# Transformer block with attention and a state-space mixer: mixer outputs stored by group, keys loaded beside the last projections, tile 0's gate inside the attention

## The chip, the cores and the metric

The kernel runs on the 8 cores of one Trainium2 chip. Two cores share one batch element, and each runs the same program on its own half. The metric is the device time of the slowest core in microseconds. A core has TensorE (PE), VectorE (DVE), ScalarE (ACT), GpSimd (POOL) and SyncE (SP). They run their own instruction streams in order and meet through semaphores; SP and POOL issue the DMAs. SBUF is the core's working memory, and PSUM is eight banks `P[0]` to `P[7]` into which PE writes.

## The reference, cut to what matters

```python
x = x + 0.5 * swiglu(rms_norm(x), ffn1...)                 # FFN1
proj = rms_norm(x) @ w_in                                  # c_q, c_kv, k_r, u
y_mla = mla_mixer(c_q, c_kv, k_r, pos, ...)                # causal attention, 4 heads
y_ssm = s5_mixer(u, ...)                                   # the mixer:
    # state scan over the sequence -> y;  g = gelu(y)
    # y_ssm = g * sigmoid(g @ w_glu + b_glu)               # the gate
y = concat(rms_norm(y_mla), rms_norm(y_ssm))
x = x + y @ w_o
x = x + memory_cross_attention(rms_norm(x), mem, ...)      # w_xq, w_xo
x = x + 0.5 * swiglu(rms_norm(x), ffn2...)                 # FFN2
```

The batch is 4, the sequence 4096, the model width 1024, the FFN width 2752, and the memory has 256 rows.

## The kernel before

**Stages.** Each core goes through three stages. Stage A (functions `a_...`) runs FFN1 and the projections of keys, values, queries and of the mixer's input u over 8 chunks of 512 tokens, and stores them in DRAM. Stage C (`c_...`) is the attention of the core's own 2048 queries, in 160 blocks of 128 keys: four tiles `m` of 512 queries, and for each two head pairs `hp`. Stage D (`d_...`) goes over the same four tiles: gate, `wo`, cross attention, FFN2. `order_d()` sets its order: `pre_d(0)` alone first, then the FFN2 steps of tile m with `pre_d(m + 1)` spread between them.

**The attention.** In block n PE makes the score of block n+1 (two matmuls with `Ka`, mask matmuls with `tri`, `below` or `away` on the diagonal, two with `KRa`), ACT takes the exponential into `PT`, and PE multiplies it with `Va` into banks 4 and 5 and sums it in bank 6. The scores alternate between two pairs of banks, so PE is at most one block ahead of ACT.

**The mixer in the attention.** `mixer_sides()` hangs the mixer's steps on blocks. Chunk c of the mixer starts at block `CB[c]` (20, 49, 78, 107); for each of four quarters come z (PE reads `U` and `L1T`), scan, turn and two y steps, of which y(c, g) with g = 0 to 7 is the last; y(3, 7) is hung on block 136. All of them share bank 7 and are done in order. DVE copies the result of y(c, g) from bank 7 into `yev[:, g]` (lines 1660 to 1664). `yev` has one copy of the 8 groups, so the DVE work of y(c, 0) waits for the stores of chunk c-1.

**The mixer's input.** Per chunk SP loads `un` (1 MB), POOL rearranges it on chip into `ud` (L1386) and issues 16 stores to `udD` (L1390), and SP loads it back as `U` with 16 DMAs (L1355).

**SP's program in the attention, `c_sp`.** It waits for `ends_a`, a list that holds the stores of the last projections, then loads queries 0, keys 0 and 1, `un` of chunk 0, queries 1, keys 2 to 7, `rots`, L1T and U, the tables TZ and CA, and `un` of chunk 1. What follows is hung on blocks: TZ and CA of chunk c at block `CB[c] + 1`, and right behind them `store_y(c - 1)`, which waits for y(c-1, 7) and issues 64 DMAs of 16 KB (128 bytes a piece). PE, ACT and DVE also begin stage C with a wait for `ends_a`.

**Behind the attention.** All engines wait for `ends_c`: the last store of the attention's output `ymD`, the last stores of y, and the last steps on the engines. Then SP loads y of tile 0 (`load_y`, 4 DMAs of 256 KB, L1744), `ycat` rows 0 to 3 from `ymD` (L1735), the residual `xs` (L1738) and FFN2's weights; POOL loads `w_glu`, `w_o`, `w_xq` and `w_xo` (L1749 to L1752), casting f32 to bf16 on the way. The gate of tile m: ACT's GELU on `yg` (L1851), DVE's copy to `gb`, PE's 16 matmuls with `w_glu` (L1775), ACT's Tanh into `gth` (L1859), a DVE product, ACT's Square, PE's sum of squares, ACT's Ln and Exp, and DVE's four `ycat` rows (L1934). `yg` and `xqf`, `gb` and `qx`, `gsq` and `xsq` are the same memory. Then `wo` runs 8 groups of 8 matmuls (L1790), four groups ahead of the DVE additions of `xs` that free the banks.

## Time and profile before

| | |
|---|---|
| median of 3 runs | 2636.54 us (2636.41 to 2640.53) |
| the profiled execution | 2632.64 us, span 2631.1 us (slowest core, core 1) |
| spans of the eight cores | 2611.9 to 2631.1 us |
| mean granted TensorE clock of the cores | 0.913 to 0.921 |
| busy in the span | PE 2174.1 us (83%), DVE 1055.4 (40%), ACT 919.2 (35%), POOL 229.5 (9%) |
| chain that ended last | PE 61%, DVE 14%, ACT 7%, DMA 6%, SP's issue 5% |

Busy time is the sum of an engine's instructions; the idle time ahead of an instruction is given with its releaser, the event that came last before it started. The granted clock is the share of full speed (2.4 GHz) that TensorE was given; 0.50 is its lower level, 1.2 GHz. The attention stands at about 1357 to 1846 us of the span. The sums of the prediction are made against 2632.64 us, the execution whose trace was read.

### The profile page before, as it was taken

The numbers are of one execution on the slowest core, as the hardware profiler recorded it, in microseconds if no ns is written. First come the engines' busy times: TensorE is split into PE (matmuls) and PEld (weight loads), VectorE is DVE, ScalarE is ACT, GpSimd is POOL, SyncE is SP. The second block draws the span as 40 slices with busy tenths as digits, with TensorE's granted clock in tenths as the row PEclk, the third lists the DMA queues.
The fourth block names the chain that finished last, engine by engine and source line by source line (L and its number), as shares of the span: only waits on it lengthen the run. The fifth ranks groups of instructions, "written<-read, shape, count | busy, mean of one in ns | idle before, by whom it ended". The sixth has DMA issues, their size and how long they took to land.

```text
span 2631.1 us, 30293 instructions; the slowest of 8 cores (2611.9 to 2631.1 us)
## 1 busy us (share of the span) xinstructions
PE 2174.1 (83%) x10132; PEld 921.0 (35%) x10132; DVE 1055.4 (40%) x2136; ACT 919.2 (35%) x1506; POOL 229.5 (9%) x341
## 2 busy tenths in 40 slices
PE   5869998998989989999846856758165999989997
PEld 2424443443433434444312212212022434434443
DVE  2113356465574644342432634522243343343421
ACT  2403353443434433332434323325133233342310
...
GB/s 199 167 158 188 204 226 181 214 165 151 204 157 168 178 147 192 157 164 131 116 69 260 65 73 88 44 31 17 208 9 112 100 123 166 109 199 93 101 167 87
DMA packets 158920, 367.69 MB, mean 140 GB/s; under 512 B 62896, under 2 KB 78896, under 8 KB 156464
## 3 DMA queue, kind: packets, MB, share of 16 engines
...
## 4 chain that ended last, share of the span: by engine, by line
PE 61%; DVE 14%; ACT 7%; DMA 6%; SPq 5%; issue 5%; POOL 1%; DVEq 0%; ACTq 0%; POOLq 0%
PE ps L384 13%; PE ps L365 12%; PE ps L371 11%; SPq L1342 3%; PE ps L1790 2%; PE ps L592 2%; PE ps L1466 2%; PE ps L1433 2%; DMA wgu<-i_ffn_wgu 2%; DVE hs L956 2%; DVE hbf L949 1%; DMA wd<-i_ffn_wd 1%; DMA xqf<-yD 1%; PE ps L1470 1%; PE ps L1804 1%
## 5 line engine op out<-in xcount | busy, mean ns | idle before, releaser
L365 PE MATMUL ps<-hbf,wgu 128*128 128x512 bf16 x1408 | 338.8, 384 | 22.2 <-DVE act L407 7.5
L384 PE MATMUL ps<-act,wd 128*128 128x512 bf16 (+1 forms) x1408 | 326.2, 384 | 25.4 <-DMA wd<-i_ffn_wd 25.3
L371 PE MATMUL ps<-hbf,wgu 128*128 128x512 bf16 x1344 | 320.6, 382 | 0.0
L407 DVE TENSOR_TENSOR act<-ps,sil 128x512 bf16<-128x512 f32 (+1 forms) x176 | 121.5, 690 | 307.4 <-PE ps L371 173.1
L1558 ACT ACTIVATE PT<-ps 128x1024 bf16<-128x1024 f32 (+3 forms) x160 | 142.9, 895 | 269.9 <-PE ps L1445 269.8
L384 PEld LDWEIGHTS ps<-act,wd 128*128 128x128 bf16 (+1 forms) x1408 | 137.3, 99 | 213.3 <-issue 66.9
L365 PEld LDWEIGHTS ps<-hbf,wgu 128*128 128x128 bf16 x1408 | 138.7, 99 | 187.6 <-issue 34.2
L371 PEld LDWEIGHTS ps<-hbf,wgu 128*128 128x128 bf16 x1344 | 132.6, 99 | 161.8 <-issue 5.7
L365 PE MATMUL ps<-hbf_d,wgu_d 128*128 128x512 bf16 x704 | 169.7, 385 | 15.1 <-DVE hbf_d L1957 15.1
L395 ACT ACTIVATE sil<-ps 128x512 f32<-128x512 f32 (+1 forms) x176 | 104.8, 595 | 194.3 <-PE ps L365 176.8
L384 PE MATMUL ps<-act_d,wd_d 128*128 128x512 bf16 x704 | 160.1, 380 | 0.0
L371 PE MATMUL ps<-hbf_d,wgu_d 128*128 128x512 bf16 x672 | 160.1, 381 | 0.0
L407 DVE TENSOR_TENSOR act_d<-ps,sil_d 128x512 bf16<-128x512 f32 x88 | 60.8, 696 | 203.4 <-PE ps L371 163.7
L698 ACT ACTIVATE hs<-xs 128x512 bf16<-128x512 f32 x64 | 40.4, 631 | 290.2 <-DVE xs L412 290.2
L412 DVE SCALAR_TENSOR_TENSOR xs<-ps,xs 128x512 f32<-128x512 f32 x64 | 44.1, 690 | 179.8 <-PE ps L384 179.5
L1433 PE MATMUL ps<-Qa,Ka 128*128 128x512 bf16 (+3 forms) x320 | 92.2, 372 | 27.5 <-DMA Va<-VD 27.5
L365 PEld LDWEIGHTS ps<-hbf_d,wgu_d 128*128 128x128 bf16 x704 | 69.4, 99 | 101.3 <-issue 21.3
L384 PEld LDWEIGHTS ps<-act_d,wd_d 128*128 128x128 bf16 x704 | 67.6, 98 | 93.4 <-issue 17.8
L1875 ACT ACTIVATE hs_d<-xs_d 128x512 bf16<-128x512 f32 x64 | 40.4, 631 | 160.3 <-DVE xs_d L1945 160.3
L1466 PE MATMUL ps<-PT,Va 128*128 128x512 bf16 (+3 forms) x320 | 91.0, 365 | 5.9 <-ACT PT L1558 4.7
L371 PEld LDWEIGHTS ps<-hbf_d,wgu_d 128*128 128x128 bf16 x672 | 66.2, 99 | 80.9 <-issue 2.9
L1790 PE MATMUL ps<-ycat,w_o 128*128 128x512 bf16 x256 | 66.5, 412 | 27.0 <-DVE ycat L1934 27.0
...
## 6 DMA issues: line engine op xcount, KB each, us to landing
wgu<-wguB SPq DMA_DIRECT2D x116, 512.0 KB, 5.6
wgu_d<-wguB SPq DMA_DIRECT2D x84, 512.0 KB, 3.6
...
wgu<-i_ffn_wgu POOLq DMA_DIRECT2D x52, 512.0 KB, 14.3
...
xs<-i_xT SPq DMA_DIRECT2D x8, 2048.0 KB, 13.3
...
wguB<-wgu SPq DMA_DIRECT2D x21, 512.0 KB, 10.2
```

The costliest lines, as they stand in the source:

```text
L365: i = e.matmul(pg, lhsT=wt[:, k, 0:128], rhs=F["hbf"][:, k, :], start=k == 0, stop=k == 7)
L371: i = e.matmul(pu, lhsT=wt[:, k, 128:256], rhs=F["hbf"][:, k, :], start=k == 0, stop=k == 7)
L384: i = e.matmul(P[d % 4], lhsT=F["wd"][0:fs, s, f, :], rhs=F["act"][0:fs, f, :], start=f == 0, stop=f == NF - 1)
L395: e.activation(out=F["sil"][0:fs, f % 2, :], in_=P[2 * f % 4][0:fs, :], func=AF.Silu).then_inc(*ACs.up("sil", p, f))
L407: e.tensor_tensor(out=F["act"][0:fs, f, :], in0=up, in1=F["sil"][0:fs, f % 2, :], op=ALU.mult).then_inc(*DVs.up("act", p, f))
L592: i = e.matmul(b, lhsT=w_in[:, k, o:o + 128], rhs=hs[:, k, :], start=k == 0, stop=k == 7)
L956: e.scalar_tensor_tensor(out=hs[:, k, :], in0=F["xs"][c % 2][:, k, :], scalar=cst("g_mix", k), in1=F["rstd"][:, :], op0=ALU.mult, op1=ALU. ...
L1342: e.dma_start(out=yD[c, :, :, m, t, k, :].rearrange("g h j -> h g j"), in_=yev[16 * k:16 * k + 16, :, t, 32 * m:32 * m + 32]).then_inc(*dm ...
L1433: e.matmul(P[b + z][:, c0:512], lhsT=Ka[:, kb // 4, 2 * hp + z, ks], rhs=Qa[:, m % 2, 2 * hp + z, c0:512], start=True, stop=False)
L1466: e.matmul(P[4 + z][:, c0:512], lhsT=Va[:, kb, h * 128:(h + 1) * 128], rhs=PT[:, s, z, c0:512], start=i == 0, stop=i == ln - 1)
L1558: e.activation(out=PT[:, n % 4, :, c0:512], in_=PS[:, b:b + 2, c0:512], func=AF.Exp, scale=SCALE).then_inc(*ACs.up("exp", n))
L1790: i = e.matmul(b, lhsT=w_o[:, k, d * 128:(d + 1) * 128], rhs=ycat[:, k, :], start=k == 0, stop=k == 7)
```

## The change

**Early start.** The key tiles are split by chunk (`Kt[c]`, `KRt[c]`, `Vt[c]`), and the tiles of SBUF stand in another order, so that queries and keys 0 to 3 lie where nothing of the last projections is still in use. SP loads queries 0, keys 0 to 3 and queries 1 after the last `down` of FFN1. Then it waits for `ends_a` and loads `un` of chunk 0, `rots`, keys 4 and 5, L1T, U, TZ, CA, `un` of chunk 1 and keys 6 and 7. PE's stage C waits for `res(7, 7)` in place of `ends_a`, and ahead of block 0's product with V for the last four banks of stage A; ACT's has no wait, DVE's waits for `down(7, 7)`.

**Stores by group.** `yD` has another layout. `store_y(c, g)` is one DMA of 128 KB (1-KB pieces) for each group, hung behind the block of y(c, g), with one semaphore for each g. The DVE work of y(c, g) waits only for group g of the chunk before. In this layout a tile's y lies in pieces of 128 bytes: `load_y` is 8 DMAs per tile, of 1024 pieces each.

**Tile 0's gate in the attention.** `gate_sides()` hangs the steps on blocks 142 to 157; they use bank 7. SP loads y of tile 0 at block 123 (chunks 0 to 2) and block 138 (chunk 3). POOL's loads of `w_glu`, `w_o` and `w_xq` wait for the stores of chunk 3's y in place of `ends_c`; `w_xo` still waits for `ends_c`. `pre_d(0)` has no gate steps, and `gth` has four slots in place of two.

```diff
+def gate_sides():
+    return {GB: [("gelu", 0)], GB + 2: [("glu", 0, 0)], GB + 4: [("glu", 0, 1)], GB + 6: [("glu", 0, 2)], GB + 8: [("glu", 0, 3)],
+            GB + 9: [("tanh", 0)], GB + 11: [("gsq", 0)], GB + 13: [("gsum", 0)], GB + 15: [("yn", 0)]}
 def pre_d(m):
-    gu = {0: [("gelu", m)], 1: [("glu", m, 0), ("glu", m, 1)], 2: [("glu", m, 2), ("glu", m, 3)], 4: [("gsum", m), ("yn", m)]}
+    gu = {}
+    if m:
+        gu = {0: [("gelu", m)], 1: [("glu", m, 0), ("glu", m, 1)], 2: [("glu", m, 2), ("glu", m, 3)], 4: [("gsum", m), ("yn", m)]}
...
-    yD = dscr("yD", [4, 8, 16, 4, 2, 8, 32], F32)
+    yD = dscr("yD", [4, 8, 8, 16, 2, 4, 32], F32)
...
+    def load_kv(e, w, c):
+        s = dma["kv_in%d" % c]
+        w.wait_ge(*w.at("st_kn", c, "kn"))
+        w.wait_ge(*w.at("st_kn", c, "kr"))
+        w.wait_ge(*w.at("st_v", c))
+        e.dma_start(out=Kt[c][:, :, :], in_=KnD[:, c, :, :]).then_inc(*s.up())
...
     def c_sp(e, w):
+        w.wait_ge(*w.at("down", 7, 7))
+        w.wait_ge(*w.at("st_own", 6))
+        w.wait_ge(*w.at("hb2", 6, 7))
+        load_q(e, w, 0)
+        for c in range(4):
+            load_kv(e, w, c)
+        load_q(e, w, 1)
         for k in ends_a:
             w.wait_ge(*w.at(*k))
...
+        load_un(e, w, 0)
         e.dma_start(out=rots[:, :, :, :, :].rearrange("p c a q k -> p c (a q k)"), in_=rotD.rearrange("p c a x -> p c (a x)")
                     ).then_inc(*dma["rot_in"].up("rots"))
+        load_kv(e, w, 4)
+        load_kv(e, w, 5)
         load_first(e, w, 0)
         load_second(e, w, 0)
         load_un(e, w, 1)
+        load_kv(e, w, 6)
+        load_kv(e, w, 7)
         for n, m, hp, i, ln, kb, c0, mask in BL:
...
+            for kind, c, g in MS.get(n - 1, []):
+                if kind == "y":
+                    store_y(e, w, c, g)
...
                 if c and n == CB[c] + 1:
                     load_second(e, w, c)
-                    store_y(e, w, c - 1)
...
-        store_y(e, w, 3)
+            if n == CB[3] + 16:
+                for c in range(3):
+                    load_y(e, w, 0, c)
+            if n == GB - 4:
+                load_y(e, w, 0, 3)
...
-    def store_y(e, w, c):
-        w.wait_ge(*w.at("y", c, 7, "free"))
-        for m in range(4):
-            for k in range(8):
-                for t in range(2):
-                    e.dma_start(out=yD[c, :, :, m, t, k, :].rearrange("g h j -> h g j"),
-                                in_=yev[16 * k:16 * k + 16, :, t, 32 * m:32 * m + 32]).then_inc(*dma["y_out"].up("y_st", c))
+    def store_y(e, w, c, g):
+        w.wait_ge(*w.at("y", c, g, "free"))
+        e.dma_start(out=yD[c, :, g, :, :, :, :].rearrange("k h t m j -> k h (t m j)"),
+                    in_=yev[:, g, :, :].rearrange("p t x -> p (t x)")).then_inc(*dma["y_out%d" % g].up("y_st", c, g))
...
     def c_pe(e, w):
-        for k in ends_a:
-            w.wait_ge(*w.at(*k))
+        w.wait_ge(*w.at("res", 7, 7))
+        last_banks = BANK_ORDER[-4:]
...
+            if n == 0:
+                for k in last_banks:
+                    w.wait_ge(*w.at(*k, "free"))
...
+            for it in GS.get(n, []):
+                gate_pe(e, w, it)
...
     def c_act(e, w):
-        for k in ends_a:
-            w.wait_ge(*w.at(*k))
...
+            for it in GS.get(n - 1, []):
+                gate_act(e, w, it)
...
     def c_dve(e, w):
-        for k in ends_a:
-            w.wait_ge(*w.at(*k))
+        w.wait_ge(*w.at("down", 7, 7))
...
+            for it in GS.get(n - 1, []):
+                gate_dve(e, w, it)
...
             if c:
-                w.wait_ge(*w.at("y_st", c - 1))
+                w.wait_ge(*w.at("y_st", c - 1, g))
...
+    def gate_pe(e, w, it):
+        if it[0] == "glu":
+            d = it[2]
+            w.wait_ge(*w.at("gb", 0))
+            w.wait_ge(*w.at("w_glu"))
+            bank7_pe(w, it)
+            for k in range(4):
+                i = e.matmul(P[7], lhsT=w_glu[:, k, d * 128:(d + 1) * 128], rhs=gb[:, k, :], start=k == 0, stop=k == 3)
...
+    def gate_act(e, w, it):
+        if it[0] == "gelu":
+            w.wait_ge(*w.at("yg", 0))
+            for c in range(4):
+                e.activation(out=yg[:, c, :], in_=yg[:, c, :], func=AF.Gelu_apprx_tanh).then_inc(*ACs.up("gelu", 0, c))
+        elif it[0] == "tanh":
+            for d in range(4):
+                w.wait_ge(*w.at("glu", 0, d, "free"))
...
+        elif it[0] == "gsq":
+            for d in range(4):
+                w.wait_ge(*w.at("gm", 0, d))
+                e.activation(out=gsq[:, d, :], in_=yg[:, d, :], func=AF.Square, scale=0.5).then_inc(*ACs.up("gsq", 0, d))
+        elif it[0] == "gsum":
+            w.wait_ge(*w.at(*it, "ss"))
+            rsqrt_act(e, w, it, P[7], rx_write(w, it), 512)
...
     def d_sp(e, w):
         w.wait_ge(*w.at("cast2"))
         for k in ends_c:
             w.wait_ge(*w.at(*k))
-        load_y(e, w, 0)
         load_m(e, w, 0)
...
-    def load_y(e, w, m):
+    def load_y(e, w, m, c):
         if m:
             w.wait_ge(*w.at("qx", m - 1, 3))
-        for c in range(4):
-            e.dma_start(out=yg[:, c, :], in_=yD[c, :, :, m, :, :, :].rearrange("g h t k j -> (g h) (t k j)")).then_inc(*dma["yg_in"].up("yg", m))
+        else:
+            w.wait_ge(*w.at("ud_st", 3))
+            for g in range(8):
+                w.wait_ge(*w.at("y_st", c, g))
+        for t in range(2):
+            e.dma_start(out=yg[:, c, 256 * t:256 * t + 256].rearrange("p (k j) -> p k j", k=8),
+                        in_=yD[c, :, :, :, t, m, :].rearrange("k g h j -> (g h) k j")).then_inc(*dma["yg_in"].up("yg", m))
...
     def d_pool(e, w):
-        for k in ends_c:
-            w.wait_ge(*w.at(*k))
+        for g in range(8):
+            w.wait_ge(*w.at("y_st", 3, g))
         e.dma_start(out=w_glu[:, :, :], in_=W["w_glu"].rearrange("p (k f) -> p k f", k=4)).then_inc(*dma["wglu_in"].up("w_glu"))
         e.dma_start(out=w_o[:, :, :], in_=W["w_o"].rearrange("p (k f) -> p k f", k=8)).then_inc(*dma["wo_in"].up("w_o"))
         e.dma_start(out=w_xq[:, :, :], in_=W["w_xq"].rearrange("p (k f) -> p k f", k=8)).then_inc(*dma["wxq_in"].up("w_xq"))
+        for k in ends_c:
+            w.wait_ge(*w.at(*k))
         e.dma_start(out=w_xo[:, :, :], in_=W["w_xo"].rearrange("p (k f) -> p k f", k=4)).then_inc(*dma["wxo_in"].up("w_xo"))
```

Three places in the order of instructions show the move. First SP from the last projections' weight loads into the attention, before (posi is the last load of stage A, Qa and QRa are queries, Ka, KRa and Va keys and values):

```order
L1201 DMA posi<-i_pos 128x512 [waits dve_done]
L1416 DMA Qa<-QnD 128x4x256 [waits act_done,dve_done,pe_done,own_out,u_out,kn_out,kr_out,v_out,qn_out,qr_out]
L1417 DMA QRa<-QrD 128x2x256
L1416 DMA Qa<-QnD 128x4x256
L1417 DMA QRa<-QrD 128x2x256
L1302 DMA Ka<-KnD 128x2048
L1303 DMA KRa<-krD 128x1024
L1304 DMA Va<-VD 128x2048
L1302 DMA Ka<-KnD 128x2048
L1303 DMA KRa<-krD 128x1024
L1304 DMA Va<-VD 128x2048
L1334 DMA un<-uD 128x4096
```

and after the change:

```order
L1210 DMA posi<-i_pos 128x512 [waits dve_done]
L1471 DMA Qa<-QnD 128x4x256 [waits pe_done,own_out]
L1472 DMA QRa<-QrD 128x2x256
L1471 DMA Qa<-QnD 128x4x256
L1472 DMA QRa<-QrD 128x2x256
L1341 DMA Kt0<-KnD 128x2048 [waits kn_out,kr_out,v_out]
L1342 DMA KRt0<-krD 128x1024
L1343 DMA Vt0<-VD 128x2048
L1341 DMA Kt1<-KnD 128x2048 [waits kn_out,kr_out,v_out]
```

The wait for the stores (u_out, kn_out, qn_out and the others) stood ahead of the first query load; now it stands 20 rows further down, ahead of `un`, behind keys 0 to 3 and queries 1:

```order
L1343 DMA Vt3<-VD 128x2048
L1471 DMA Qa<-QnD 128x4x256
L1472 DMA QRa<-QrD 128x2x256
L1471 DMA Qa<-QnD 128x4x256
L1472 DMA QRa<-QrD 128x2x256
L1392 DMA un<-uD 128x4096 [waits act_done,dve_done,pe_done,own_out,u_out,kn_out,kr_out,v_out,qn_out,qr_out]
L1356 DMA rots<-rotD 128x1024
L1341 DMA Kt4<-KnD 128x2048
L1342 DMA KRt4<-krD 128x1024
```

Second, SP around the loads of TZ and CA of mixer chunk 1, before (yD are the stores of y, ymD that of the attention's output, L1T a table of the next chunk):

```order
L1367 DMA TZ0<-stripD 16x8x256 [waits pe_done]
L1367 DMA TZ0<-stripD 16x8x256 x7
L1367 DMA TZ1<-stripD 16x8x128 x8
L1368 DMA CA<-CAD 128x2176
L1342 DMA yD<-yev 16x8x32 [waits dve_done]
L1342 DMA yD<-yev 16x8x32 x63
L1318 DMA ymD<-ymn 512x1x512 [waits dve_done]
L1349 DMA L1T<-L1D 128x2x1024 [waits pe_done]
```

and after:

```order
L1397 DMA yD<-yev 8x16x256 [waits dve_done] x2
L1422 DMA TZ0<-stripD 16x8x256 [waits pe_done]
L1422 DMA TZ0<-stripD 16x8x256 x7
L1422 DMA TZ1<-stripD 16x8x128 x8
L1423 DMA CA<-CAD 128x2176
L1397 DMA yD<-yev 8x16x256 [waits dve_done]
L1370 DMA ymD<-ymn 512x1x512 [waits dve_done]
L1397 DMA yD<-yev 8x16x256
L1397 DMA yD<-yev 8x16x256 [waits dve_done] x3
L1404 DMA L1T<-L1D 128x2x1024 [waits pe_done]
L1410 DMA U<-udD 16x2048 [waits ud_out]
L1410 DMA U<-udD 16x2048 x15
```

The 64 stores behind CA are gone; stores of single groups stand ahead of TZ and between the later loads, each behind its own DVE operation.

Third, ACT in the last blocks of the attention (PT is the exponential of a block, lnd and rden the denominators), before:

```order
L1558 ACTIVATE PT<-ps 128x1024 [waits pe_done] x3
L1558 ACTIVATE PT<-ps 128x2x128 [waits pe_done]
L1558 ACTIVATE PT<-ps 128x1024 [waits pe_done] x2
L1532 ACTIVATE lnd<-ps 128x512 [waits pe_done]
L1538 ACTIVATE rden<-lnd 128x512 [waits act_done]
L1539 ACTIVATE rden<-lnd 64x512
L1540 ACTIVATE rden<-lnd 64x512
L1547 ACTIVATE ysq<-ymla 128x512 [waits dve_done]
L1547 ACTIVATE ysq<-ymla 128x512
L549 ACTIVATE lnd<-ps,eps_t 128x512 [waits pe_done,act_done]
L551 ACTIVATE lnd<-lnd 128x512 [waits act_done]
L1851 ACTIVATE xqf<-xqf 128x512 [waits ym_out,dve_done,act_done,y_out,pool_done,yg_in]
```

and after:

```order
L1616 ACTIVATE PT<-ps 128x1024 [waits pe_done] x2
L1748 ACTIVATE xqf<-xqf 128x512 [waits yg_in]
L1748 ACTIVATE xqf<-xqf 128x512 x3
L1616 ACTIVATE PT<-ps 128x1024 [waits pe_done]
L1616 ACTIVATE PT<-ps 128x2x256 [waits pe_done]
L1616 ACTIVATE PT<-ps 128x1024 [waits pe_done] x3
L1616 ACTIVATE PT<-ps 128x2x128 [waits pe_done]
L1616 ACTIVATE PT<-ps 128x1024 [waits pe_done] x3
L1752 ACTIVATE gth<-gth,hglu 128x512 [waits dve_done] x4
L1616 ACTIVATE PT<-ps 128x2x256 [waits pe_done]
L1616 ACTIVATE PT<-ps 128x1024 [waits pe_done]
L1756 ACTIVATE xsq<-xqf 128x512 [waits dve_done] x4
```

GELU on xqf (the memory of yg) stood behind the last work of the attention, with a wait for its stores (ym_out, y_out); now it stands between exponentials and waits for the load of y alone (yg_in), and Tanh and Square stand between later ones.

## Rows read from the trace of the kernel before

**Rows 1.** Timeline of PE, its starts behind five gaps (start us, us, engine line, idle).

```profile
1385.33 1.01 PE L1433 MATMUL ps<-Qa,Ka 128*128 128x512 bf16 x2 [27.47 <-DMA Va<-VD]
...
1436.94 1.07 PE L1504 MATMUL ps<-U,L1T 128*64 128x256 bf16 x8 [16.26 <-DMA U<-udD]
...
1558.88 1.87 PE L1453 MATMUL ps<-ysq,ones_bf 128*128 128x512 bf16 x4 [25.56 <-DVE yev L1664]
...
1655.36 1.07 PE L1504 MATMUL ps<-U,L1T 128*64 128x256 bf16 x8 [28.25 <-DVE yev L1664]
...
1748.04 1.07 PE L1504 MATMUL ps<-U,L1T 128*64 128x256 bf16 x8 [26.75 <-DVE yev L1664]
```

**Rows 2.** Chain that ended last, 1370 to 1440 us (start us, us, what).

```profile
1378.86 11.92 DMA un<-uD
1390.91 7.60 POOL ud L1386
...
1399.11 7.84 POOL udD L1390 x15
```

**Rows 3.** Timeline ahead of the attention, DVE's first mask tile.

```profile
1368.99 0.23 DVE L1578 CAST tri<-consts 128x128 bf16<-128x128 f32 x1 [4.49 <-DMA QrD<-Qr]
```

**Rows 4.** Timeline of SP: issue of U of chunk 1, and of y's stores.

```profile
1499.04 8.44 SPq L1355 DMA_DIRECT2D U<-udD  x16
...
1714.19 31.34 SPq L1342 DMA_DIRECT2D yD<-yev  x64
```

**Rows 5.** DMA issues, 1357 to 1850 us (xcount, KB each, median us to landing).

```profile
un<-uD SPq DMA_DIRECT2D x4, 1024.0 KB, 7.7
udD<-ud POOLq DMA_DIRECT2D x64, 64.0 KB, 3.6
```

**Rows 6.** Windows: span, busy PE, PEld, DVE, ACT, POOL, granted clock, DMA share, GB/s.

```profile
1564.00:1566.00 2.00, 2.00 (x8) 0.38 (x6) 0.39 (x2) 0.81 (x1) 0.00 (x0) 0.50 0.00 0
1572.00:1574.00 2.00, 2.00 (x14) 0.74 (x12) 1.79 (x4) 1.42 (x2) 0.00 (x0) 1.00 0.63 212
1800.00:1820.00 20.00, 19.98 (x106) 5.83 (x106) 0.00 (x0) 11.64 (x13) 0.00 (x0) 1.00 0.21 34
1996.00:2003.20 7.20, 0.00 (x0) 0.00 (x0) 0.00 (x0) 0.00 (x0) 0.00 (x0) 0.65 1.01 306
```

**Rows 7.** Chain that ended last, 1846 to 1925 us.

```profile
1849.62 0.34 SPq L1744
...
1894.92 8.81 DVE ycat L1934 x4
...
1903.97 16.66 PE ps L1790 x64
```

**Rows 8.** DMA issues behind the attention, 1846 to 1904 us.

```profile
xs_d<-x1D SPq DMA_DIRECT2D x1, 2048.0 KB, 49.3
...
w_xq<-i_w_xq POOLq DMA_DIRECT2D x1, 1024.0 KB, 28.9
w_xo<-i_w_xo POOLq DMA_DIRECT2D x1, 1024.0 KB, 35.3
```

**Rows 9.** DMA issues, 1980 to 2020 us (the loads of tile 1).

```profile
xs_d<-x1D SPq DMA_DIRECT2D x1, 2048.0 KB, 13.2
...
ycat<-ymD SPq DMA_DIRECT2D x1, 512.0 KB, 8.9
```

**Rows 10.** Timelines of ACT and SP at the gates of tiles 1 and 2.

```profile
2003.27 1.28 ACT L1851 ACT_TABLE_LOAD   x1 [13.97 <-DMA xqf<-yD]
2004.57 2.19 ACT L1851 ACTIVATE xqf<-xqf 128x512 f32<-128x512 f32 x4
...
2009.39 0.69 ACT L1859 ACTIVATE gth<-ps,hglu 128x512 f32<-128x512 f32 x1 [0.72 <-PE ps L1775]
...
2158.84 1.97 SPq L1744 DMA_DIRECT2D xqf<-yD  x4
...
2172.49 1.28 ACT L1851 ACT_TABLE_LOAD   x1
```

More of the change, by code:

```diff
@@ L317, in emit @@
            + ["wd_in%d" % i for i in range(3)] + ["wd_cast%d" % i for i in range(3)] + ["wd_out%d" % i for i in range(3)]
[L318 removed]
+           + ["kv_in%d" % i for i in range(8)] + ["y_out%d" % i for i in range(8)]}
     consts = sb(stack, "consts", [128, NCONST], F32)
@@ L1266, in emit @@
     tri = sb(Cs, "tri", [128, 128], BF16)
+    below = sb(Cs, "below", [128, 128], BF16)
+    away = sb(Cs, "away", [128, 2], BF16)
     lnd = sb(Cs, "lnd", [128, 512], F32)
@@ L1271, in emit @@
     ry = lnd
+    for c in range(4):
+        kv_tiles(c)
     ymn = sb(Cs, "ymn", [128, 4, 512], BF16)
+    for c in range(4, 7):
+        kv_tiles(c)
     un = sb(Cs, "un", [128, T], BF16)
@@ L1665, in mixer_dve @@
                                    op0=ALU.mult, op1=ALU.add).then_inc(*DVs.up(*it, "free"))
-    ends_c = [("ym", 3), ("ymn", 3), ("ynorm", 3, "r"), ("yss", 3), ("y_st", 3), ("turn", 3, 3), ("turns", 3, 3), ("y", 3, 7, "free")]
-    FA = dict(F)
-    Ds = contextlib.ExitStack()
-    ffn_tiles(Ds, "_d")
-    FD = dict(F)
-    w_o = sb(Ds, "w_o", [128, 8, 1024], BF16)
-    w_xq = sb(Ds, "w_xq", [128, 8, 512], BF16)
-    w_xo = sb(Ds, "w_xo", [128, 4, 1024], BF16)
-    ycat = sb(Ds, "ycat", [128, 8, 512], BF16)
@@ new lines, in gate_dve @@
+    def gate_dve(e, w, it):
+        if it[0] == "gelu":
+            for c in range(4):
+                w.wait_ge(*w.at("gelu", 0, c))
+                e.tensor_copy(out=gb[:, c, :], in_=yg[:, c, :]).then_inc(*DVs.up("gb", 0))
+        elif it[0] == "glu":
+            w.wait_ge(*w.at(*it, "p"))
+            e.tensor_copy(out=gth[:, it[2], :], in_=P[7]).then_inc(*DVs.up(*it, "free"))
+        elif it[0] == "tanh":
+            for d in range(4):
+                w.wait_ge(*w.at("gth", 0, d))
+                w.wait_ge(*w.at("gb", 0))
+                e.scalar_tensor_tensor(out=yg[:, d, :], in0=gth[:, d, :], scalar=1.0, in1=yg[:, d, :], op0=ALU.add, op1=ALU.mult
+                                       ).then_inc(*DVs.up("gm", 0, d))
+        elif it[0] == "yn":
+            yn_dve(e, w, 0)
@@ new lines, in yn_dve @@
+    def yn_dve(e, w, m):
+        kk = ("gsum", m)
+        w.wait_ge(*w.at(*kk, "r"))
+        if m:
+            w.wait_ge(*w.at("wo", m - 1, 7, "p"))
+        for d in range(4):
+            o = ycat[:, 4 + d, :].rearrange("p (j k) -> p k j", k=L)
+            e.scalar_tensor_tensor(out=o, in0=yg[:, d, :].rearrange("p (k j) -> p k j", k=L), scalar=hglu[:, 4 + d:5 + d],
+                                   in1=rx[:, rx_slot(kk)[0], :].rearrange("p (k j) -> p k j", k=L), op0=ALU.mult, op1=ALU.mult
+                                   ).then_inc(*DVs.up("yn", m))
+        ev.now[kk + ("read",)] = ev.now[("yn", m)]
@@ L1692, in emit @@
+    ends_c = [("yn", 0), ("ym", 3), ("ymn", 3), ("ynorm", 3, "r"), ("yss", 3), ("turn", 3, 3), ("turns", 3, 3), ("y", 3, 7, "free")] + [("y_st", 3, g) for g in range(8)]
     RX = {}
@@ L1720, in d_sp @@
                 if f == 1 and m == 0:
-                    load_y(e, w, 1)
+                    for c in range(4):
+                        load_y(e, w, 1, c)
                 if f == 1 and m < 3:
@@ L1728, in d_sp @@
                 if d == 6 and m < 2:
-                    load_y(e, w, m + 2)
+                    for c in range(4):
+                        load_y(e, w, m + 2, c)
     def load_m(e, w, m):
@@ L1927, in d_dve @@
             elif kind == "yn":
-                kk = ("gsum", m)
-                w.wait_ge(*w.at(*kk, "r"))
-                if m:
-                    w.wait_ge(*w.at("wo", m - 1, 7, "p"))
-                for d in range(4):
-                    o = ycat[:, 4 + d, :].rearrange("p (j k) -> p k j", k=L)
-                    e.scalar_tensor_tensor(out=o, in0=yg[:, d, :].rearrange("p (k j) -> p k j", k=L), scalar=hglu[:, 4 + d:5 + d],
-                                           in1=rx[:, rx_slot(kk)[0], :].rearrange("p (k j) -> p k j", k=L), op0=ALU.mult, op1=ALU.mult
-                                           ).then_inc(*DVs.up("yn", m))
-                ev.now[kk + ("read",)] = ev.now[("yn", m)]
+                yn_dve(e, w, m)
             elif kind in ("wo", "xo"):
```

80 lines of the change are left out of this document (46 added, 34 removed).

## The prediction

> **What bounds the kernel now.** I read the gaps of PE first. From the last projections to the end of the attention PE stands still five times for over 15 us [rows 1], and the release beside each gap says why. 27.5 us pass before the first score: every engine of the attention waits until the last projection's outputs are stored, and the first key tiles are loaded only then. 16.3 us pass for U, the rearranged mixer input of chunk 0. Then come 25.6, 28.3 and 26.8 us, all behind the same thing: DVE may not overwrite yev before the 64 stores of the chunk ahead have landed, and PE waits behind DVE in order. The second thing read is the chain behind the attention [rows 7]: its last store has landed at 1849.6, when SP issues the first load of what follows; then the mixer output is loaded, tile 0's gate and its ycat rows are made, and only then `wo` runs, whose 64 matmuls end at 1920.6. That is 71.0 us. What follows, 710 us of cross attention and second FFN, is not touched but for one load.
>
> All sums are made against the profiled execution, 2632.6 us (span 2631.1). The median of the runs is 2636.5, 3.9 higher; I add half of that, 2, at the end.
>
> **The early start.** PE's first score no longer needs the stores. The score of block 0 is masked, though, and DVE makes the mask tiles behind its last projection work; it is free at 1364.5, 4.49 us ahead of the time at which it made them [rows 3]. So the first score ends near 1366, 20 us earlier than the one that began at 1385.3, and the point at which PE asked for U, 1436.9 - 16.3 = 1420.7 [rows 1], comes to 1400. But PE then needs U, and U's chain still starts when the last store lands, 1369 [rows 3]. Before, `un` was issued behind loads of queries and keys and landed after 11.92 us; then came POOL's copy, sixteen POOL stores, sixteen U loads and their landing, to 1436.9 [rows 1, 2]. Now `un` is the first load after 1369, with keys 0 to 3 long in. Later chunks show the unhindered prices: `un` 7.7, a 64 KB landing 3.6 [rows 5], U's issue 8.44 [rows 4]. So 1369 + 7.7 + 7.6 + 0.6 + 8.4 (POOL's issue) + 3.6 + 8.4 + 3.6 = 1409. PE waits for U some 9 us and z of chunk 0 starts 28 us earlier. Bounds: 37 if U is there before PE (1400); 10 if the chain takes its old 58 us from `un`'s issue (1427). I take **-28**, since the later chunks are the nearest rows. The loads of keys 0 to 3 lie beside the last projections, where PE and DVE wait for each other and SP has nothing else to issue; I cost them at nothing.
>
> **The stores of yev.** 64 stores of 16 KB per chunk, issued one after the other for 31.34 us [rows 4], become eight of 128 KB, each waiting for its own group's DVE operation, and the next chunk waits per group, some 29 blocks later. The waits of 25.6, 28.3 and 26.8 go: **-81**. Is something else late there? Outside the gaps PE is busy 19.98 of 20 us with ACT at 11.64 [rows 6], and the steps of POOL and SP between (the `ud` copies, L1T, U) stay at their blocks. SP now has a store ahead of the TZ and CA loads of the next chunk: **+2** (0 to 6). After a stall PE also restarts at the lower of its two clock levels: granted 0.50 (1.2 GHz) at 1564 with PE fully busy after the gap, full from 1572 [rows 6]. Half of that time, 12 us there and, as I estimate, 4 after each of the other two, comes back: about **-8**. Bounds of all three together: -70 (another wait of 15 us or so appears) to -95.
>
> **The gate out of the way.** After the attention SP loads ycat and xs, and `wo` may start when ycat is in. Before, xs landed 49.3 us after its issue, among POOL's weight casts, only just ahead of its use [rows 8]; moving the gate alone would have won little. But `w_glu`, `w_o` and `w_xq` are moved too, ahead of the attention's end. Without casts ycat took 8.9 and xs 13.2 behind other loads [rows 9]. One cast, `w_xo`, is still issued at that time; by the landings it takes 35.3 - 28.9 = 6.4 us [rows 8]. So ycat at +7, PE's first four `wo` groups to +16, xs at 1 + 13.2 + 6.4 = +20; then DVE frees the banks and the last four groups take 4 x 2.1 (16.66 / 8 [rows 7]): +28 after the store, against 71.0: **-43** (-33 if xs comes ten later; -47 if PE alone counts, 7 + 16.7).
>
> **The gate inside the attention.** PE gets 20 more matmuls of 512 columns, 0.26 each at most by the 64 of `wo` [rows 7]: 5. ACT gets four GELU in 2.2, four Tanh in 2.8, four Square, Ln and Exp at no more than Tanh's 0.69 each, 4.1, and four table loads of 1.28 [rows 10]: 14.2 in all. It has 8.4 of 20 us to spare [rows 6], but the work comes in lumps between two softmax exponentials, and PE runs only one block ahead: a lump of 4.8 (table, GELU, table) lets PE wait some 3.5, Tanh 4, Square 1. Together **+12** (5 if ACT hides all, 19 if nothing hides). The ycat rows, 8.81 us on DVE [rows 7], now start some three blocks (5 us) ahead of the end, and DVE's last attention work queues behind them: **+3** (0 to 9). GELU waits for the last quarter of tile 0's y, and ACT's exponentials queue behind it, so PE does too. That load is issued when y of the last group is stored, five blocks (some 8 us) ahead of use, and the twice as large ycat landed in 8.9 behind other loads [rows 9]: 0, with the first rival below.
>
> **The loads of y.** They become 8 loads per tile in 128-byte pieces, 8192 of them, where 4 loads of 2 KB pieces stood. The nearest rows are the old stores, of 128-byte pieces too: 34 GB/s at a DMA share of 0.21, so 162 GB/s at full share, 6.5 us for a megabyte, against 3.4 at 306 GB/s [rows 6]. Tile 1's load is waited for now (ACT stood 13.97 us [rows 10]), so it pays the 3 and a little for four more issues: **+4**. Tiles 2 and 3 have some 13 us from issue to GELU's table load (2158.84 to 2172.49 [rows 10]) and need 10 to 12: 0. Bounds 0 to 20.
>
> **Sum.** -28 - 81 + 2 - 8 - 43 + 12 + 3 + 4 = -139: 2632.6 - 139 = 2493.6, and 2 for the median: 2495.6, say **2495 us**. The time shrinks by about 100 up to the attention's end and by 40 behind it.
>
> **Rivals.**
> *Tile 0's y is caught behind the casts.* POOL issues `w_glu`, `w_o` and `w_xq` at the moment at which SP issues y's last quarter. Loads beside casts were slow before: xs 49.3 against 13.2 [rows 8, 9]. If the 2048 small pieces don't get through ahead of the casts, they end with them, 28.9 us after the issue [rows 8]; ACT and PE wait 28.9 + 2 - 8 = 23: 2518. For it: xs, and that SP's and POOL's issue follow the same event. Against it: this load is only 256 KB, and its two DMAs are issued within a microsecond, while the casts come one after the other. The Trainium skill ("DMA: Bandwidth & Descriptors", Queues, rings and completion order) says that a DMA engine takes turns between its queues packet by packet; by that rule a queue of small pieces beside one of large ones gets a small share of the bytes, which is this rival. xs at 49.3 us agrees.
> *U's chain is no shorter* (1427 above): +18, 2513. Against it: the landings of the later chunks.
> *Small pieces are read at a higher price than they are written.* At 40 ns a piece on each of 16 engines a tile takes 512 x 40 = 20 us: 13 more for tile 1, 9 each for tiles 2 and 3: 2526.
> *Slower than before, by the same mechanism.* If a piece of 128 bytes takes as long as one of 2 KB (3.4 us x 16 / 512 = 107 ns), a tile takes 55 us; tile 1 pays 51, tiles 2 and 3 some 43 each, tile 0's quarter 8: 2636, and no gain is left. From about 110 ns on the change loses; at 120 ns it is 2657. Against it: the stores' 34 GB/s at share 0.21 is 13 ns a piece. The Trainium skill (the same page, Specifications) names 512 bytes as the least piece for full rate; the 34 GB/s of 128-byte stores agree in direction, and no run here shows a load in such pieces.
> *The change doesn't do what it says:* the keys are early, but PE gains nothing by it. In part that is the forecast: the 28 come from U's chain, not from the 27.5 of the first gap.
>
> **Chances.** Forecast (2475 to 2512) 0.62; casts 0.17; U's chain 0.07; dearer pieces 0.08; slower 0.03; faster still than 2475, where the bounds of start, gate and ACT all fall well, 0.03. The range 2470 to 2530 takes all but the slow rival and the outer ends. 0.2% is 5 us, about what a measurement of this kernel can tell from no change: faster 0.96, same 0.01, slower 0.03.
>
> **What would show it.** PE idle under 15 us before z of chunk 0, which starts near 1409; no wait of DVE for yD; at most one PE gap over 10 us from there to block 142; gaps of 3 to 4 us at the ACT lumps behind it; `wo` starting 5 to 9 us behind the attention's last store and paced by xs; tile 1's GELU waiting some 4 us longer. A gap above 15 us before tile 0's GELU, or U landing after 1420, would make the number wrong; GELU of tiles 2 and 3 waiting for loads would show the dearer pieces.

## The result, and the profile after

The changed kernel takes 0.9603 of the time before (95% interval 0.9582 to 0.9624). On the median before, 2637.86 us of five runs, that is 2533 us, some 105 us less. The forecast was 2495 us with a range of 2470 to 2530, so the change is faster, as forecast, but the time lies above the range. In two of the changed kernel's five runs the cores of one die or of both show a lower granted clock (0.81 to 0.90); such runs are left out of every ratio, and such cores of every trace, below.

The trace of the changed kernel that is read here is of a second run of the same code: 2527.45 us, span 2525.9. From its page:

```profile
span 2525.9 us, 29992 instructions; the slowest of 8 cores (2499.9 to 2525.9 us)
...
PE 2154.8 (85%) x9934; PEld 920.9 (36%) x10132; DVE 1056.8 (42%) x2140; ACT 917.5 (36%) x1507; POOL 230.6 (9%) x341
```

The stages show where the time went. Each number is a mean over the eight cores of the stretch between two of these points: block 0's first score, the first and the last z of the mixer, the start of the attention's last matmul with V, the issue of the last `ymD` store, the first `wo` matmul, FFN2's first matmul, the end.

| stretch (us) | before | after | difference | forecast |
|---|---|---|---|---|
| start to first score | 1385.3 | 1359.6 | -25.7 | |
| to the first z | 49.5 | 44.3 | -5.2 | -28 with the row above |
| to the last z | 338.5 | 252.2 | -86.3 | -87 (-81, +2, -8) |
| to the last product with V | 53.5 | 86.5 | +33.0 | +12 |
| to the issue of the last store | 14.4 | 17.6 | +3.2 | +3 |
| to the first `wo` | 55.2 | 10.0 | -45.2 | |
| to FFN2's first matmul | 78.9 | 92.1 | +13.2 | -43 with the row above |
| to the end | 647.1 | 652.8 | +5.7 | +4 |
| sum | 2622.3 | 2515.2 | -107.1 | -139 |

Two rows miss: the end of the attention by 21 us, and the stretch from the last store to FFN2 (-32.0 against -43) by 11. The timeline of the slowest core (0) shows both, PE's rows answering to [rows 1] and [rows 7], ACT's to [rows 10]:

```profile
1362.62 0.37 PE L1494 MATMUL ps<-below,tri 128*128 128x128 bf16 x2 [6.73 <-DVE away L1639]
...
1400.77 0.63 PE L1564 MATMUL ps<-U,L1T 128*64 128x256 bf16 x8 [3.41 <-DMA U<-udD]
...
1683.04 0.99 SPq L1851 DMA_DIRECT2D xqf<-yD  x2
...
1683.54 0.62 POOL L1857 DMA_DIRECT2D w_glu<-i_w_glu  x1 [75.89 <-DMA yD<-yev]
1684.15 0.56 POOL L1858 DMA_DIRECT2D w_o<-i_w_o  x1
1684.69 0.56 POOL L1859 DMA_DIRECT2D w_xq<-i_w_xq  x1
...
1710.51 1.28 ACT L1748 ACT_TABLE_LOAD   x1 [21.12 <-DMA xqf<-yD]
1711.80 2.19 ACT L1748 ACTIVATE xqf<-xqf 128x512 f32<-128x512 f32 x4
1714.01 1.28 ACT L1616 ACT_TABLE_LOAD   x1
...
1716.85 0.63 PE L1524 MATMUL ps<-PT,Vt 128*128 128x512 bf16 x1 [25.33 <-ACT PT L1616]
...
1779.84 8.95 PE L1900 MATMUL ps<-ycat,w_o 128*128 128x512 bf16 x31 [17.02 <-DMA ycat<-ymD]
1799.28 9.66 PE L1900 MATMUL ps<-ycat,w_o 128*128 128x512 bf16 x31 [10.48 <-DVE xs_d L2046]
```

The gaps of 25 to 28 us of [rows 1] are gone. In their place stands one of 25.33 us, 33 us ahead of the attention's last product with V: ACT waits 21.12 us for the last quarter of tile 0's y, which SP issued within two microseconds of POOL's three casts, and its exponentials queue behind GELU. ACT's wait is 17.2 to 21.2 us on the eight cores, 19.8 in the mean. Behind the attention `wo` starts early, but its last four groups wait 10.48 us for `xs`. The DMA view of core 0 gives the queues over 1683 to 1687 us (first pair) and 1692 to 1704 us (second pair; columns: packets, MB, share of 16 engines), and the loads' landing times in these places (of the two y loads the median; they landed after 3.0 and 27.0 us):

```profile
q1 hardware_dynamic: 1521, 0.19, 30.3%
q0 software_dynamic: 6, 0.02, 8.0%
...
q0 software_dynamic: 139, 1.95, 97.6%
q1 hardware_dynamic: 136, 0.02, 1.7%
...
xqf<-yD SPq DMA_DIRECT2D x2, 128.0 KB, 15.0
...
xs_d<-x1D SPq DMA_DIRECT2D x1, 2048.0 KB, 26.5
...
ycat<-ymD SPq DMA_DIRECT2D x1, 512.0 KB, 8.1
```

Before the casts' data flowed, 1521 packets went through SP's queue in 4 us. Then, once the 16-KB packets of `w_o` ran, 136 of them went in 12 us, beside 139 of the casts: one for one, and each of the casts' carried 14 KB in the mean (1.95 MB / 139) and took 1.35 us of its engine (97.6% of 16 x 12 us, by 139). The other 400 or so went in the 5 us between and the 6 us behind, beside `w_glu`'s packets of 4 KB and `w_xq`'s of 8 KB.

### The profile page after: what moved, and what is told of

Same layout as the page of the kernel before. It is cut to its first block, busy times and chain, and to the rows that moved or that the text cites. A ratio compares the mean times of both kernels' runs of the same rounds, so it can differ in the third digit from the quotient of the medians.

```text
span 2634.1 us, 30190 instructions; the slowest of 8 cores (2490.4 to 2634.1 us)
## 1 busy us (share of the span) xinstructions
PE 2296.9 (87%) x10132; PEld 949.0 (36%) x10132; DVE 1054.7 (40%) x2140; ACT 918.2 (35%) x1507; POOL 229.8 (9%) x341
## 3 DMA queue, kind: packets, MB, share of 16 engines
q0 software_dynamic: 27728, 109.07, 21.2%
## 4 chain that ended last, share of the span: by engine, by line
PE 63%; DVE 14%; DMA 10%; ACT 6%; issue 4%; SPq 2%; POOL 1%; DVEq 0%; ACTq 0%; POOLq 0%
PE ps L393 14%; PE ps L374 13%; PE ps L380 12%; DMA wgu<-i_ffn_wgu 2%; PE ps L1900 2%; PE ps L601 2%; DMA wd<-i_ffn_wd 2%; DVE hs L965 2%; PE ps L1524 2%; PE ps L1488 1%; DMA xqf<-yD 1%; DMA wguB<-wgu 1%; PE ps L1914 1%; PE ps L1947 1%; DVE hbf L958 1%
## 5 line engine op out<-in xcount | busy, mean ns | idle before, releaser
L374 PE MATMUL ps<-hbf_d,wgu_d 128*128 128x512 bf16 x704 | 203.9, 443 | 11.7 <-DVE hbf_d L2058 11.7
L393 PE MATMUL ps<-act_d,wd_d 128*128 128x512 bf16 x704 | 193.2, 436 | 0.0
L380 PE MATMUL ps<-hbf_d,wgu_d 128*128 128x512 bf16 x672 | 191.1, 436 | 0.0
L374 PEld LDWEIGHTS ps<-hbf_d,wgu_d 128*128 128x128 bf16 x704 | 77.0, 110 | 123.0 <-issue 121.9
L1524 PE MATMUL ps<-PT,Vt 128*128 128x512 bf16 (+3 forms) x320 | 90.7, 365 | 32.6 <-ACT PT L1616 31.6
L393 PEld LDWEIGHTS ps<-act_d,wd_d 128*128 128x128 bf16 x704 | 74.7, 108 | 120.8 <-issue 120.8
L380 PEld LDWEIGHTS ps<-hbf_d,wgu_d 128*128 128x128 bf16 x672 | 73.3, 109 | 104.2 <-issue 102.6
L1900 PE MATMUL ps<-ycat,w_o 128*128 128x512 bf16 x256 | 76.4, 458 | 32.8 <-DMA ycat<-ymD 15.2
L404 ACT ACTIVATE sil_d<-ps 128x512 f32<-128x512 f32 x88 | 52.4, 596 | 145.1 <-PE ps L374 145.0
## 6 DMA issues: line engine op xcount, KB each, us to landing
xs<-i_xT SPq DMA_DIRECT2D x8, 2048.0 KB, 11.7
```

What stands on the lines that cost most here:

```text
L374: i = e.matmul(pg, lhsT=wt[:, k, 0:128], rhs=F["hbf"][:, k, :], start=k == 0, stop=k == 7)
L380: i = e.matmul(pu, lhsT=wt[:, k, 128:256], rhs=F["hbf"][:, k, :], start=k == 0, stop=k == 7)
L393: i = e.matmul(P[d % 4], lhsT=F["wd"][0:fs, s, f, :], rhs=F["act"][0:fs, f, :], start=f == 0, stop=f == NF - 1)
L404: e.activation(out=F["sil"][0:fs, f % 2, :], in_=P[2 * f % 4][0:fs, :], func=AF.Silu).then_inc(*ACs.up("sil", p, f))
L1524: e.matmul(P[4 + z][:, c0:512], lhsT=Vt[kb // 4][:, kb % 4, h * 128:(h + 1) * 128], rhs=PT[:, s, z, c0:512], start=i == 0, stop=i == ln - 1)
L1900: i = e.matmul(b, lhsT=w_o[:, k, d * 128:(d + 1) * 128], rhs=ycat[:, k, :], start=k == 0, stop=k == 7)
```

## The experiments

**e1: two casts behind y.** For e0 (the changed kernel again) to e3 there is no ratio on record; they are judged by their traces.

```diff
         e.dma_start(out=w_glu[:, :, :], in_=W["w_glu"].rearrange("p (k f) -> p k f", k=4)).then_inc(*dma["wglu_in"].up("w_glu"))
+        w.wait_ge(*w.at("yg", 0))
         e.dma_start(out=w_o[:, :, :], in_=W["w_o"].rearrange("p (k f) -> p k f", k=8)).then_inc(*dma["wo_in"].up("w_o"))
```

> The changed kernel once more, beside which the next three stand, for a trace that is read on all cores. Both theories: about 2530 us. In its trace ACT should wait 15 to 20 us for y ahead of tile 0's GELU, and xs should land some 24 us behind its issue.

> POOL's loads of w_o and w_xq wait until the last quarter of tile 0's y has landed; w_glu stays where it was. Theory A (the small pieces of y take turns with the large packets of the w_o and w_xq casts): ACT's wait ahead of GELU falls from about 19 us to under 5, and the time by 14 to 20, to about 2513. Rival B (the 2048 pieces take that long by themselves): the wait stays at 15 us or more, and so does the time, about 2530. If the time stays although the wait goes, the weights have come late for wo instead.

Timeline of ACT and DMA issues, core 0:

```profile
1676.90 1.28 ACT L1748 ACT_TABLE_LOAD   x1 [0.15 <-DMA xqf<-yD]
...
w_xq<-i_w_xq POOLq DMA_DIRECT2D x1, 1024.0 KB, 18.7
...
xqf<-yD SPq DMA_DIRECT2D x2, 128.0 KB, 4.3
```

ACT's wait fell to 0.2 to 2.1 us on the eight cores, the stretch from the last z to the last product with V from 86.5 to 67.7 us, and FFN2 starts 19.3 us earlier in the mean (1843.1 against 1862.4). The run's time does not show it: 2524.35 us, where about 2513 was expected, since from FFN2 to the end cores 0 and 1 take 671 and 678 us at a granted clock of 0.92, the other six 650 to 658 at 0.96. The weights were in time: PE never waited for `w_o`. Theory A holds, and rival B falls: beside `w_glu` alone the two DMAs of small pieces land in 2.6 and 6.0 us on core 0 (the 4.3 is their median), the second one in 6.0 to 8.0 on the eight cores, against 23.0 to 27.1 in the changed kernel.

**e2 and e3: large pieces on the load.**

```diff
-    yD = dscr("yD", [4, 8, 8, 16, 2, 4, 32], F32)
+    yD = dscr("yD", [4, 8, 16, 4, 2, 8, 32], F32)
...
+        for t in range(2):
+            e.dma_start(out=yD[c, g, :, :, t, :, :].rearrange("h m k j -> k h m j"),
+                        in_=yev[:, g, t, :].rearrange("p (m j) -> p m j", m=4)).then_inc(*dma["y_out%d" % g].up("y_st", c, g))
...
+        e.dma_start(out=yg[:, c, :], in_=yD[c, :, :, m, :, :, :].rearrange("g h t k j -> (g h) (t k j)")).then_inc(*dma["yg_in"].up("yg", m))
```

> yD in the layout of the kernel before: each group is stored as two DMAs in 128-byte pieces, and a tile's y is loaded as four DMAs in 2-KB pieces; the casts come when they came. Theory A: 128 pieces in place of 2048 are through before the casts of 16-KB packets begin; ACT's wait ahead of GELU falls under 5 us, and tiles 1 to 3 win 3 to 10 us besides: 2503 to 2513. Rival C (whatever is loaded beside casts loses to them by its bytes): the wait ahead of GELU stays over 12 us, and only tiles 1 to 3 win: about 2524. Rival D (the stores in small pieces take back what the loads win): DVE waits for yD again, and the time rises above 2530.

> Both edits of the two runs before: w_o and w_xq behind tile 0's y, and 2-KB pieces on the load. Theory A: both take away the same wait, so it is no more than 3 us faster than the better one of them, about 2505. If the two add up (each some 15 us), there are two causes, and not one.

e2, timeline and DMA issues of core 4, where the casts still came 0.6 us behind the load:

```profile
1695.18 1.28 ACT L1749 ACT_TABLE_LOAD   x1 [0.35 <-DMA xqf<-yD]
...
w_xq<-i_w_xq POOLq DMA_DIRECT2D x1, 1024.0 KB, 23.9
...
xqf<-yD SPq DMA_DIRECT2D x1, 256.0 KB, 6.1
```

With the same bytes in 128 pieces the load lands in 6.1 us, and ACT waits 0.4 us on this core and less on the others: rival C falls, the bytes alone do not hold the load back. In this core's DMA records the load's last piece starts at 1694.4 us and the first 16-KB packet of `w_o` at 1695.5: 128 pieces are through before the large packets begin, as theory A has it. How they would fare beside these, no run shows. e3 shows no wait either, so the two edits remove one and the same cause. From FFN2's start to the end e3 takes 647 us on each of the six cores read, as before; the changed kernel takes 647 to 665. With the stores in 128-byte pieces the mixer takes 256.5 us on these cores against 252.2.

**e4 and e5: the two halves of the early start.** e4 gives PE, ACT and DVE their old wait for `ends_a`; e5 leaves them early and moves `un`:

```diff
-        load_un(e, w, 0)
...
         load_kv(e, w, 4)
         load_kv(e, w, 5)
+        load_un(e, w, 0)
```

> Of the early start only SP's part is kept: PE, ACT and DVE begin the attention behind the last projections' stores again, while queries, keys 0 to 3 and un of chunk 0 are loaded as in the changed kernel. Theory A (the 28 us come from the shorter chain of un and U): the mask tiles come some 5 us later, PE's wait of 1 to 4 us for U takes up part of that, and z of chunk 0 starts 2 to 5 us later: about 2533. Rival E (they come from PE's earlier first score): z of chunk 0 starts 10 us or more later, about 2540 or above.

> The early start is kept on all engines, but un of chunk 0 is issued behind rots and keys 4 and 5 in place of ahead of them. Theory A: un starts 4 to 5 us later and shares its time with 2.5 MB of other loads, so U lands and z of chunk 0 starts 8 to 14 us later, and PE's wait for U grows by as much: about 2540. Rival E: z of chunk 0 moves by less than 4 us, about 2530.

e4 takes 0.9601 (0.9578 to 0.9624) of the time before, the same as the changed kernel. Its first score starts at 1379.6 us in the mean (1364.4 and 1362.4 in e6 and e7, which ran on the same chip with the early start), its first z at 1414.3 (1409.2 and 1407.6): of 16 us, 6 are left at z, and none that the ratio can tell (6 us either way). That is 1 us outside theory A's 2 to 5, and short of rival E's 10. e5 takes 0.968 (0.9658 to 0.9702), 20 us more than the changed kernel (about 2553 us, where 2540 was expected); its first z stands at 1422.6, 14 us later. The other 6 us no run explains. Timeline of PE, core 0:

```profile
1422.00 1.07 PE L1564 MATMUL ps<-U,L1T 128*64 128x256 bf16 x8 [14.66 <-DMA U<-udD]
```

PE waits for U 14.66 us, not 3.41. The gain of the early start is U's chain; the early score is nearly nothing by itself.

**e6 and e7: what xs waits for.** Both on top of e1. The first added line, on POOL, is in both; the second, on SP ahead of FFN2's weights, in e7 alone.

```diff
+        w.wait_ge(*w.at("xr", 0))
         e.dma_start(out=w_xo[:, :, :], in_=W["w_xo"].rearrange("p (k f) -> p k f", k=4)).then_inc(*dma["wxo_in"].up("w_xo"))
...
         load_m(e, w, 0)
+        w.wait_ge(*w.at("xr", 0))
         for i in range(NS):
```

> On top of e1 (w_o and w_xq behind tile 0's y), POOL's load of w_xo waits until xs of tile 0 has landed. If the cast of w_xo is what xs waits for, xs lands 6 to 8 us earlier (18 in place of some 24 us behind its issue), PE's wait for it halves, and the time is 5 to 8 below e1's. If FFN2's first weights are, nothing moves.

> As the run before, and SP's nine loads of FFN2's first weights wait for xs too. xs then shares its time with ycat alone and should land 12 to 14 us behind its issue; PE's four last groups of wo start within 3 us of the first four's end: 8 to 11 us below e1's time. FFN2's first weights have 80 us still, so nothing is given back there. If they were needed earlier than that, PE would wait for wgu at FFN2's start.

DMA issues and timeline of PE, core 0, e6:

```profile
xs_d<-x1D SPq DMA_DIRECT2D x1, 2048.0 KB, 20.5
...
1769.84 8.99 PE L1902 MATMUL ps<-ycat,w_o 128*128 128x512 bf16 x32 [5.05 <-DVE xs_d L2048]
```

and e7:

```profile
xs_d<-x1D SPq DMA_DIRECT2D x1, 2048.0 KB, 12.1
...
1755.48 16.52 PE L1903 MATMUL ps<-ycat,w_o 128*128 128x512 bf16 x64 [15.43 <-DMA ycat<-ymD]
```

In the mean of eight cores `xs` lands after 24.8 us in the changed kernel, 23.6 in e1 (17.2 to 28.1), 17.0 in e6 and 11.7 in e7: `w_xo` costs it 6.5, FFN2's first weights 5.4. The stretch from the last store to FFN2 takes 102.1 us in the changed kernel, 93.4 in e6 and 88.5 in e7, the last being 45.6 less than before. The ratios are 0.9534 (0.9506 to 0.9561) and 0.9503 (0.9485 to 0.9522).

**e8: the old stores.** The 64 stores per chunk and the old wait come back for chunks 0 to 2 (`store_all` is the old loop over m, k and t).

```diff
-                if kind == "y":
+                if kind == "y" and c == 3:
                     store_y(e, w, c, g)
...
                     load_second(e, w, c)
+                    store_all(e, w, c - 1)
...
-                w.wait_ge(*w.at("y_st", c - 1, g))
+                w.wait_ge(*w.at("y_st", c - 1))
```

> The changed kernel with the 64 stores of 16 KB for chunks 0 to 2 of the mixer, at their old place and with the old wait of the next chunk's first group for all of them; chunk 3 stays with stores by group, so that the gate starts as before. Forecast's step (the three waits of 25 to 28 us are the stores' issue, and nothing else is late there): from z of chunk 0 to the last z it takes about 87 us longer than the 252 of the changed kernel, and the time is about 2615. Rival (other loads have since moved up and fill the gap, or the lower clock behind a stall was counted twice): under 70 us, below 2600.

The mixer's stretch takes 328.8 us, 76.6 more than in the changed kernel, between the 87 of the forecast's step and the 70 of the rival; the ratio is 0.9894 (0.9866 to 0.9921), 2610 us. The waits of PE in that stretch, core 0 (us in total, times, longest):

```profile
PE ps L1573 <- DVE yev L1734: 66.7, 8, 28.3
PE ps L1517 <- DVE yev L1734: 25.1, 1, 25.1
```

The three gaps are back at 25.1, 28.3 and 26.7 us, in size and place as in [rows 1]. e8 brings back the 64 issues and the wait for all of them together, and does not part them; the size of the pieces is not the cause, as e2 and e3 store in 128-byte pieces too and have no such gap. The other 10 us of the 86.3 are told below.

**e9: the gate behind the attention again**, on top of e7, with its loads still ahead.

```diff
 def gate_sides():
+    return {}
...
-    if m:
+    if m >= 0:
```

> On top of e7 (casts and first weights out of the way) tile 0's gate goes back behind the attention, with its weights and y still loaded ahead. Forecast's reading (the gate in the attention costs 10 to 13 us there and takes 20 to 25 us out of the path behind it, and the larger part of the old 71 us were loads): 5 to 15 us slower than e7, about 2516. Rival F (the gate's own work was the path): 25 us slower or more, 2532. Rival G (the lumps on ACT cost what is won): within 3 us of e7.

The ratio is 0.9511 (0.9484 to 0.9539), that of e7 0.9503: no difference. Timeline of PE, core 4:

```profile
1730.97 6.55 PE L1889 MATMUL ps<-qx,w_glu 128*128 128x512 bf16 x16 [12.60 <-DVE qx L2034]
...
1755.45 16.63 PE L1904 MATMUL ps<-ycat,w_o 128*128 128x512 bf16 x64 [11.94 <-DVE ycat L1786]
```

From the last store to `wo` it takes 32.5 us against 9.4 in e7; but the attention's end takes 53.6 against 67.4, as before the change, and the last store comes 3.3 us sooner behind it. So the gate inside wins 23.1 and pays 17.1. The 6 us that are left shrink to 2.7 in the mean span, since e7 takes 3.4 us more from FFN2 to the end, most of it on core 7, where ACT waits 7.4 and 6.5 us for y at tiles 2 and 3; why e9 has no such core, no run settles. My reading of 5 to 15 us was too high, and rival G is the nearer one.

**e10 and e11.** e10 loads ycat's first rows at block 138, since tile 0's part of `ymD` is stored long before; e11 adds the layout of e2.

```diff
                 load_y(e, w, 0, 3)
+                w.wait_ge(*w.at("ym", 0))
+                w.wait_ge(*w.at("y", 3, 7, "free"))
+                e.dma_start(out=ycat[:, 0:4, :], in_=ymD[:, :, 0:512]).then_inc(*dma["ym_in"].up("ycm", 0))
```

> On top of e7 the attention's output for tile 0, which has been in DRAM since the second tile, is loaded into ycat at block 138 in place of behind the attention. wo then starts some 6 us earlier, right behind the last store; xs lands some 11 us behind its issue and holds the last four groups for 2 to 3 us: 2 to 5 us below e7. If DVE's work on the last blocks is what wo waits for, nothing moves.

> What the runs before suggest, together: w_o and w_xq behind tile 0's y, w_xo and FFN2's first weights behind xs, ycat's rows of tile 0 loaded early, and yD in the old layout, so that a tile's y is loaded in 2-KB pieces. Against e10 the stretch from FFN2's start to the end should fall from some 652 us to 647 on every core, as in the two runs with large pieces, and the spread between the cores with it; the stretch of the mixer should take 4 to 6 us more. If the two cancel, about 2503; if the slowest core gains most from steady tiles, 2490 to 2500.

In e10 `wo` starts 4.9 us behind the last store's issue (9.4 in e7); its runs, 2502.36 and 2505.59 us, can't be told from e7's 2504.33 to 2510.47. In e11 the stretch from FFN2 to the end is 646.8 us in the mean, between 644.8 and 648.2 on all cores, where e10 has 648.2 to 657.2; the mixer takes 256.7 against 254.2. Its runs take 2490.64 to 2521.26 us, the ratio 0.9457 (0.9363 to 0.9551). It beats both kernels of this study; against e7 the interval is too wide to tell.

## Why the prediction was wrong

**The early start: right, a little small.** z of chunk 0 starts 30.9 us sooner (forecast 28). PE asks for U at 1397.4 and waits 3.41 us on core 0 (forecast 1400 and 9; 0.8 to 3.4 on the eight cores): U's chain was sooner than I summed. That the gain is the chain and not the score is shown by e4 and e5.

**The stores of yev: right in sum, by parts that I had sized wrong or not seen.** On core 1 the stretch is 252.1 us against 341.1 before. The windows view gives PE's busy time in it (second number) and the granted clock (third from the end), first after the change, then before in the four stretches between the gaps:

```profile
1408.00:1660.10 252.10, 227.65 (x1281) 76.99 (x1283) 151.15 (x284) 114.93 (x139) 104.90 (x134) 0.95 0.40 106
```

```profile
1436.90:1533.30 96.40, 80.50 (x427) 27.05 (x427) 62.31 (x100) 38.87 (x50) 64.09 (x80) 0.85 0.44 106
1558.90:1627.10 68.20, 64.09 (x344) 20.99 (x344) 37.26 (x72) 30.45 (x37) 27.46 (x36) 0.91 0.33 82
1655.40:1721.30 65.90, 61.83 (x340) 20.36 (x340) 36.22 (x72) 31.46 (x37) 12.94 (x18) 0.96 0.23 56
1748.00:1778.00 30.00, 29.90 (x170) 10.19 (x172) 15.89 (x34) 13.02 (x15) 0.00 (x0) 0.93 0.00 1
sum 260.50, PE 236.32 PEld 78.58 DVE 151.68 ACT 113.81 POOL 104.49; mean PE 59.08 PEld 19.65 DVE 37.92 ACT 28.45 POOL 26.12
```

The three gaps are 80.6 us (forecast 81), and 8.7 us of busy time come back with the clock. The forecast had 8 for that and put it down to the three gaps alone; e8 does not bear this out. On the cores whose matmuls are all on record PE is busy 234.2 us before, 231.1 in e8, which has the gaps again, and 227.1 in the changed kernel: the gaps account for 4 of 7 us, and for the other 3 no run settles the cause. Two things offset each other: PE now waits 3.2 to 7.2 us for CA (0.4 to 1.8 before, and 0.3 to 2.2 in e8, without the new stores ahead of CA's load; forecast +2), and a gap of 7.4 to 8.1 us, which the forecast does not name, is gone on seven of eight cores (last section).

**The gate inside the attention: the lumps were sized right in sum.** In e1 the attention's end takes 14.2 us more than before, with ACT's wait for y at 1.2 in the mean; so the lumps cost 13, forecast 12 (its parts add up to 13.5), and ycat's rows 3.2, forecast 3. The parts differ: on core 4 of e1 PE's gap behind GELU is 4.3 us (forecast 3.5) and those behind Tanh and Square 0.9 and 0.7 (forecast 4 and 1), while PE is busy 7 us longer than in e9 (forecast 5).

**Tile 0's y: the step that failed.** I set this wait at 0 and gave it a rival, 23 us by the landing of the casts; it came at 19.8. What I held against it was that the load is only 256 KB and issued within a microsecond. Both are true and neither decides: some 1500 of the 2048 pieces were through before the casts' data flowed, and the rest had to share the engines with the casts' packets. In core 0's DMA records of the 12 us above the two alternate: 125 of `w_o`'s 128 packets of 16 KB start within 15 ns behind a 128-byte piece. e1 (two of the casts later) and e2 (few pieces, through before these packets begin) each remove the wait. The Trainium skill ("DMA: Bandwidth & Descriptors", Queues, rings and completion order) has a DMA engine take turns between its queues packet by packet, a packet being typically 9 to 17 descriptors. The trace agrees with the turns; here a turn was one record.

**The gate out of the way: the mechanism right, one term left out.** `ycat` landed in 4.5 to 8.1 us (forecast 7), but `xs` in 24.8 in the mean, where I had 13.2 + 6.4. The cast costs 6.5 by e6; what I left out are the 5 MB of FFN2's weights that SP issues right behind it, 5.4 by e7. On core 1, on whose trace the sum was made, `xs` is in 25.9 us behind SP's first load (forecast 20) and `wo` ends at 36.4 (forecast 28): 8 of the 11 us. The other 3 are the core, whose 71.0 us was the longest path before (from 64.4 us on); the row gives the mean. With both loads out of the way (e7) it is -45.6, near the -47 that I gave for PE alone. What I did not see is that half of this gain needs no moved gate: in e9 the earlier loads alone bring the stretch from the last store to FFN2 to 111.5 us, from 134.1 before and against 88.5 in e7.

**The loads of y: the mean near, the spread missed.** Tile 1's GELU waits 16.3 us in the mean, 12.1 before: the 4 of the forecast. The mean of the stretch is +5.7, and four of the eight cores pay 3 to 4. But the changed kernel's cores need 647 to 665 us from FFN2 to the end, where before all need 646.9 to 647.4; core 3, which needs the 665 and ends within 1 us of the slowest, waits 7.6 us at tile 3 too. This is a part of the rival of the dearer pieces, and e3 and e11 remove it.

Together: -139, +19.8 for y, +1.2 for the rest of the attention's end, +11 behind it, +1.7 for the tiles, -2.9 and +0.9 for start, mixer and ycat make -107.3; measured are -107.1.
